# Moving the state products of two heads behind later projections in TensorE's order

**Profiler page.** One profiled execution on the slowest core, in us unless ns is written; L12 is line 12 of the kernel. 1 busy time (PEld: TensorE's weight loads), 2 busy tenths in 40 slices (PEclk: granted clock), 3 DMA queues, 4 the chain that ended last, 5 costly groups with the idle time before them and its releaser, 6 DMA issues.

```text
span 824.5 us, 18378 instructions; the slowest of 8 cores (819.2 to 824.5 us)
## 1 busy us (share of the span) xinstructions
PE 798.2 (97%) x5754; PEld 478.5 (58%) x5754; DVE 464.3 (56%) x919; ACT 428.9 (52%) x734; POOL 413.6 (50%) x430
## 2 busy tenths in 40 slices
PE   5999999999999999999999999989999999999995
PEld 2566656656656656656657566545555555555442
DVE  2447658768768767678768677542121121122777
ACT  1638657648557658567557577343211211211886
POOL 5235668564667564676664666562212221221465
PEclk9999999999999999999999999999999999999998
DMA  8956845543635544526741335862508211111494
GB/s 115 165 96 104 155 97 110 129 96 98 153 78 124 135 91 98 131 75 124 166 72 61 89 97 116 155 147 103 91 12 154 52 30 22 52 52 52 156 318 171
DMA packets 51964, 89.49 MB, mean 109 GB/s; under 512 B 29296, under 2 KB 34432, under 8 KB 50720
## 3 DMA queue, kind: packets, MB, share of 16 engines
q1 hardware_dynamic: 41872, 58.88, 26.1%
q0 software_dynamic: 10000, 29.45, 22.6%
HBM read 85.18 MB, written 26.28 MB: 135 GB/s over the span
## 4 chain that ended last, share of the span: by engine, by line
PE 87%; DMA 4%; ACT 3%; DVE 2%; issue 2%; POOL 1%; DVEq 0%; SPq 0%; ACTq 0%; POOLq 0%
PE PS L726 31%; PE PS L899 26%; PE PS L739 11%; PE PS L964 7%; DMA wu<-wp 2%; PE PS L791 2%; PE PS L794 2%; PE PS L752 1%; DMA S<-s 1%; DMA kd<-keT 1%; PE PS L827 1%; PE PS L772 1%; PE PS L829 1%; PE PS L767 1%; PE PS L850 1%
## 5 line engine op out<-in xcount | busy, mean ns | idle before, releaser
L726 PE MATMUL PS<-xT,wu 128*128 128x512 bf16 x944 | 219.5, 379 | 3.0 <-DMA wu<-wp 1.2
L726 PEld LDWEIGHTS PS<-xT,wu 128*128 128x128 bf16 x944 | 88.8, 98 | 94.2 <-issue 4.0
L471 POOL TENSOR_TENSOR mT<-m,thb 128x413 bf16<-128x413 f32 (+1 forms) x40 | 42.2, 1056 | 162.4 <-DVE thb L1464 162.4
L899 PE MATMUL PS<-xT,wu 128*128 128x413 bf16 (+1 forms) x640 | 118.9, 338 | 0.6 <-DVE so L1428 0.6
L899 PE MATMUL PS<-onT,wu 128*128 128x413 bf16 (+1 forms) x640 | 118.8, 338 | 0.0
L1458 DVE SCALAR_TENSOR_TENSOR m<-tha,PS 128x413 f32<-128x413 bf16 (+1 forms) x40 | 23.4, 585 | 133.8 <-PE PS L899 128.8
L542 POOL CAST S0b<-S 128x1024 bf16<-128x1024 f32 x32 | 33.4, 1045 | 123.8 <-DVE S L1420 66.1
L899 PEld LDWEIGHTS PS<-xT,wu 128*128 128x128 bf16 x640 | 62.3, 98 | 49.8 <-issue 0.8
L1182 ACT ACTIVATE tha<-PS 128x413 bf16<-128x413 f32 (+1 forms) x40 | 20.7, 517 | 135.2 <-PE PS L899 135.2
L899 PEld LDWEIGHTS PS<-onT,wu 128*128 128x128 bf16 x640 | 62.2, 98 | 48.8
L739 PE MATMUL PS<-wu,xT 128*128 128x256 bf16 x768 | 89.4, 272 | 0.0
(11 more groups left out here) (165 smaller groups left out, 1279.1 us busy)
## 6 DMA issues: line engine op xcount, KB each, us to landing
S<-s SPq DMA_DIRECT2D x32, 512.0 KB, 6.5
s<-S SPq DMA_DIRECT2D x32, 512.0 KB, 4.3
wu<-wp POOLq DMA_DIRECT2D x20, 512.0 KB, 10.8
wu<-fw POOLq DMA_DIRECT2D x8, 1024.0 KB, 10.0
xtp<-xtok SPq DMA_DIRECT2D x16, 512.0 KB, 5.6
y<-xn SPq DMA_DIRECT2D x16, 512.0 KB, 3.9
onT<-wp POOLq DMA_DIRECT2D x7, 512.0 KB, 11.2
xT<-xb POOLq DMA_DIRECT2D x3, 1024.0 KB, 12.7
```

The costliest lines, as they stand in the source:

```text
L471: e.tensor_tensor(mT[:, dc, t0:t0 + n], m1[k % 2][:, 0:n], thb[k % 2][:, 0:n], op=ALU.add).then_inc(mt_pool.s, mt_pool.up(k))
L726: mm = e.matmul(bank[:], lhsT=wslot(st.p, piece)[:, col:col + 128], rhs=xT[:, c, X0 + st.t0:X0 + st.t0 + BLK], start=(c == 0), stop=(c == 7))
L899: mm = e.matmul(bank[:, 0:n], lhsT=wu[:, 2 * (dc % 3) + q // 2, w0:w0 + 128], rhs=rhs, start=(c == 0), stop=(c == 7))
```

**Old kernel.**

| what | value |
|---|---|
| time, median of 3 runs | 826.93 us (826.26 to 827.53) |
| the profiled execution, its own time | 826.05 us |
| its span, slowest core | 824.5 us |
| spans of the 8 cores | 819.2 to 824.5 us |
| mean granted TensorE clock of the cores | 0.994 to 0.998 |
| TensorE busy | 798.2 us (97%) |
| VectorE busy | 464.3 us (56%) |
| ScalarE busy | 428.9 us (52%) |
| GpSimd busy | 413.6 us (50%) |
| TensorE in the chain that ended last | 87% |

**Task.**

```
o_inter = einsum('bhtk,bhkv->bhtv', qb * exp(b), S)
scores  = einsum('bhtk,bhsk,bhtsk->bhts', qb, kb, decay)
o_intra = einsum('bhts,bhsv->bhtv', scores, vb)
S_new   = exp(b_last) * S + einsum('bhsk,bhsv->bhkv', kb * exp(b_last - b), vb)
```

**Modification.** From the third step on the order of the groups in the first part of a step is another one. The update of head 0 stands behind the second `f` projection instead of in front of it, and the update of head 1 behind the `Hr` projection instead of in front of it. The test for `p` falls away, since `p` is always there from step 1 on. VectorE, ScalarE and GpSimd keep their orders. As the banks are handed out in TensorE's order, the readers that some groups wait for change with it.

```diff
         else:
             pe_fm(e, st, "f", 0)
-            if p is not None:
-                pe_scores(e, p, 0)
-                pe_update(e, p, 0)
+            pe_scores(e, p, 0)
             pe_fm(e, st, "f", 1)
-            if p is not None:
-                pe_scores(e, p, 1)
-                pe_update(e, p, 1)
-                pe_fm(e, p, "Hr", 0)
-                pe_scores(e, p, 2)
-                pe_update(e, p, 2)
+            pe_update(e, p, 0)
+            pe_scores(e, p, 1)
+            pe_fm(e, p, "Hr", 0)
+            pe_update(e, p, 1)
+            pe_scores(e, p, 2)
+            pe_update(e, p, 2)
             pe_fm(e, st, "q", 0)
```

**Forecast.** TensorE, busy 97% of the span, was taken as the bound; minus 0.6 to 1.2 us of waits plus 0 to 0.7 us at the bank gave about 0.3 us off 826.93, so 826.7 us, range 825.3 to 828.6.

**After the run.** The edit hardly moved the run time (-0.29%).

The changed kernel took 825.53 us (median of 21 runs), beside 827.15 us for the kernel before in as many runs. The ratio is 0.9971, with a 95% interval of 0.9961 to 0.9981: about 2.4 us faster, between 1.6 and 3.2. (The ratio leaves out the one run before and the three after in which the cores of a die show a lower granted clock and take longer; the two medians hold them, so their difference of 1.6 us is smaller.) The profiled execution took 825.53 us, its slowest core 824.0 us.

A forecast was written before the change was run, and what follows sets the result against it.

The forecast's parts named there:

- the longest wait for a transpose: TensorE's 1.7 us wait, of 2.3 us for transposes, was placed in the second step, whose order stays, so not gained.
- a gap of 0.18 us ahead of head 0's update: In the three steps after decode rows, closing this gap, with odd small gaps, gains 0.6 to 1.2 us at most.
- the later hand-over of a PSUM bank: Second masking ends near 269.04, weights load at 269.12: 0 to 0.05 us lost in each of 14 steps, 0 to 0.7.
- TensorE's own work and the later slack of VectorE: No matmul added or removed, so TensorE's time stays; later VectorE work has over 1 us of slack.
- The strongest way to a slower kernel: Bank hand-over misses the weight load, 0.2 us in each of 14 steps, 2.8 us, giving 829.7; slower by over 0.2%: 0.16.

**Why the prediction was right or wrong.**

The kernel became about 2.4 us faster (ratio 0.9971, 0.9961 to 0.9981); 0.3 us had been predicted, with a difference within 0.2% as the likeliest case and a chance of 0.14 for a larger gain. The main cause of the gain is one wait. In step 14 of the kernel before, TensorE stood 1.54 to 1.80 us, on every core, between the scores and the update of head 0, until the transposed keys had landed; with the update behind the second projection this wait is covered, and step 14 fell from 32.34 to 30.79 us. With head 0's update moved in that one step alone, the step fell to 30.92 us and the kernel had a ratio of 0.9984 (0.9969 to 0.9999); with everything moved except in that step, the ratio was 0.9996 (0.9985 to 1.0007).

Point by point:

- **That the longest wait for a transpose, 1.7 us, lies in the second step, which keeps its order: wrong, and this is the step that failed.** The list of waits over the whole span gave its length but not its place, and the prediction put it where the change does not reach. The same list asked for the stretch of step 14 holds it, so 1.6 us of gain were left out of the sum.
- **That a gap of 0.18 us ahead of head 0's update in the three steps after decode rows, and small gaps elsewhere, bring 0.6 to 1.2 us: wrong in size.** Step 6 stayed within 0.01 us and step 10 became 0.06 us longer, though this gap is gone in both. Another wait ends last there: the first output group needs the state of head 0 as GpSimd converts it, and GpSimd has masks for the decode rows to make first. The group starts 6.9 us behind the scores of head 0 in step 6, on all cores of both kernels, so the 0.2 us gained ahead of it turn into idle time in front of it. This is read from the traces and was not tested by a run. Only step 2 gave something, 0.26 us, and not by a transpose: the Hr projection no longer waits for the bank that a late tanh frees. With head 1's update alone moved, that step took 31.69 us as well, instead of 31.95.
- **That the later hand-over of a PSUM bank just fits and costs 0 to 0.05 us a step: right in the ordinary steps, wrong in step 10.** In step 8 the second masking ends 0.12 us ahead of the load of the query weights (it is the first query projection that waits there, not the second), and the step takes 29.96 us before and after. In step 10 the masking comes 0.27 us later and the query projection starts 5.25 to 5.43 us behind the scores instead of 5.01. Only 0.06 us of that is left in the step, as the output group behind it could not have started before 6.9 us.
- **That TensorE's own work and the later slack of VectorE are untouched: as far as the traces show, right.** The number of matmuls is the same, and no new wait of 0.4 us or more shows in the list after.
- **The strongest way to a slower kernel, 0.2 us lost at the bank in each of 14 steps:** it happened in one step, step 10.

Why the transpose of step 14 is late was settled too. In the kernel before, a DMA packet of 16384 bytes of instructions starts 1.56 to 2.12 us after the issue of the transpose, which lands in 3.93 to 4.18 us instead of 2.4. With the old order kept and only the number of warming matmuls at the start raised from 16 to 104 or 128, the packet left that place, the transpose landed in 2.40 to 2.44 us, and step 14 took 30.80 and 30.84 us on its own. With 48, a packet fell onto the transpose of step 10, and that step grew from 31.08 to 32.74 us; in step 14 it stayed on the transpose, against what was expected. That a packet at this place makes the transpose late is shown by this; in what way it holds the transpose up is not. As nothing but TensorE's program was made longer, and the packets moved (with 104 and 128 there are 51 of them on each core instead of 50), they are taken to be TensorE's own instructions. The Trainium skill, "Runtime: NRT & Kernel Launch", section "Instruction fetch mechanics", says that an engine's instruction memory is refilled by DMA in blocks of 16 KiB, or 256 instructions. This case's trace agrees with the size of the block: the packets are of 16384 bytes. The same section of the Trainium skill calls the cost of crossing into the next block mostly hidden. For TensorE's issue that may hold, but here the block costs 1.6 us by way of another transfer.

It hurts only where there is no slack. In step 14 the transpose is issued 2.58 us before the update could start (450.81 and 453.39 us on core 3); in step 8, without decode rows ahead of it, 3.69 us (260.76 and 264.45). The transpose lands in 2.4 us at best, and the update starts some 0.35 us after that (read from steps 10 and 14), so the 2.58 us are too short even without the packet: in the undisturbed step 10 the update starts 0.40 to 0.43 us behind the scores, against 0.22 in step 8. After a step with decode rows VectorE has more to do before the keys are ready, so in steps 6, 10 and 14 the transpose has no time to spare, and a packet at the wrong moment costs its whole delay. Of the measured 2.4 us the steps explain 1.75 to 1.9; the rest lies within the interval, and no other place of it was found.

**What to carry to other kernels.**

A wait in the list has a length but no place: before it is written off as outside of the change, ask for the stretch in which it lies, and look at all cores. A consumer of a DMA that stands right at the moment at which it usually lands will lose whatever delays that transfer. One independent group of matmuls in front of it helps as far as it is long: here a projection of 1.73 us hid transposes that landed in up to 3.96 us, and at 4.77 us 0.8 us of wait were left. A small gap that is closed counts only if no other wait ends behind it: follow the engine to its next wait before adding the gap to a sum. And when a build differs from another by the length of a program, instruction blocks fall elsewhere, so a difference of 1 or 2 us between two variants may come from that and not from the edit: compare step by step.

**What the runs showed of the hardware that was not expected.**

- One packet of 16384 bytes of instructions, 0.9 to 1.7 us long, delays a DMA transpose that it meets from 2.4 us to some 4 us (3.93 to 4.18 in step 14 before, 3.96 to 4.68 in step 10 with 48 warming matmuls).
- The place of this packet is a matter of how many instructions TensorE has had before: 32, 88 or 112 more matmuls at the start moved stalls of 0.6 to 1.7 us between steps 6, 10 and 14, or away, 200 to 450 us later. With 32 more it came 2.6 to 4.6 us earlier at step 10, but at most 1.5 us earlier at step 14, which stays unexplained.
